# The up-bias of the second expert loop: four matmuls an item, or a spread row copied into PSUM

**Profile.** How to read it: one execution, slowest core, us unless ns; L and a number is a source line. 1 busy time by engine, 2 the same in 40 slices (tenths; PEclk the granted TensorE clock), 3 DMA queues, 4 the chain that set the end, 5 groups by cost and what they waited for, 6 DMA issues and landing times. The chain is left out here.

```text
span 2697.9 us, 38997 instructions
## 1 busy us (share of the span) xinstructions
PE 2455.0 (91%) x11864; PEld 2006.4 (74%) x11864; DVE 2165.1 (80%) x2484; ACT 1639.6 (61%) x1922; POOL 532.6 (20%) x362
## 2 busy tenths in 40 slices
PE   7987858999979998788949999999999999999994
PEld 6846646878768887677737888888888888888883
DVE  7887657999854427886468999999999999999995
ACT  3255536777744326564217777777777777777773
POOL 1213011223200003100021122222222222222220
PEclk9988868999989998999959999999999999999997
DMA  9873236999953410201238999999999999999995
GB/s 347 285 281 107 57 132 246 360 371 383 371 192 111 141 56 1 94 1 63 81 132 310 378 368 364 367 364 366 380 373 366 362 362 362 368 374 377 370 363 169
DMA packets 258910, 711.98 MB, mean 264 GB/s; under 512 B 41377, under 2 KB 74416, under 8 KB 256594
## 3 DMA queue, kind: packets, MB, share of 16 engines
q1 hardware_dynamic: 232626, 640.70, 64.0%
q0 software_dynamic: 22240, 59.81, 7.8%
q10 hardware_dynamic: 3968, 10.49, 1.0%
HBM read 691.95 MB, written 41.49 MB: 272 GB/s over the span
## 5 line engine op out<-in xcount | busy, mean ns | idle before, releaser
L51 PE MATMUL psum_all<-sb_ring_r,sb_arena_r 128*128 128x512 f32 (+1 forms) x2352 | 909.0, 386 | 0.0
L165 DVE TENSOR_TENSOR sb_ring_r<-sb_ring,sb_hi_ring_r 128x1024 fp32r<-128x1024 f32 (+1 forms) x489 | 658.7, 1397 | 124.3 <-ACT sb_hi_ring_r L156 118.5
L156 ACT ACTIVATE sb_arena_r<-sb_ring 128x1024 fp32r<-128x1024 f32 (+1 forms) x462 | 507.5, 1153 | 160.4 <-DMA sb_ring<-in_w_gu_dram 141.6
L165 DVE TENSOR_TENSOR sb_ring_r<-sb_ring,sb_arena_r 128x1024 fp32r<-128x1024 f32 (+1 forms) x462 | 594.0, 1345 | 10.8 <-ACT sb_arena_r L156 10.4
L156 ACT ACTIVATE sb_hi_ring_r<-sb_ring 128x1024 fp32r<-128x1024 f32 (+1 forms) x489 | 554.9, 1193 | 41.9 <-DMA sb_ring<-in_w_in_dram 18.2
L51 PEld LDWEIGHTS psum_all<-sb_ring_r,sb_arena_r 128*128 128x128 f32 x2352 | 447.8, 190 | 93.0
L50 PE MATMUL psum_all<-sb_hi_ring_r,sb_arena_r 128*128 128x512 f32 (+1 forms) x1304 | 497.8, 382 | 15.3 <-DVE sb_ring_r L165 5.2
L52 PE MATMUL psum_all<-sb_hi_ring_r,sb_arena_r 128*128 128x512 f32 (+1 forms) x1304 | 493.7, 379 | 0.0
L50 PE MATMUL psum_all<-sb_arena_r 128*128 128x512 f32 x1064 | 426.8, 401 | 2.5 <-DVE sb_arena_r L2424 2.5
L52 PE MATMUL psum_all<-sb_arena_r 128*128 128x512 f32 x1080 | 427.7, 396 | 0.0
L50 PEld LDWEIGHTS psum_all<-sb_hi_ring_r,sb_arena_r 128*128 128x128 f32 x1304 | 248.4, 190 | 68.5 <-issue 10.2
(11 more groups left out here) (484 smaller groups left out, 3231.8 us busy)
## 6 DMA issues: line engine op xcount, KB each, us to landing
sb_ring<-in_w_gu_dram SPq DMA_DIRECT2D x544, 512.0 KB, 6.3
sb_ring<-in_w_dn_dram SPq DMA_DIRECT2D x272, 512.0 KB, 8.5
sb_ring<-in_w_e_gate_dram SPq DMA_DIRECT2D x36, 1024.0 KB, 7.7
sb_ring<-in_w_e_up_dram SPq DMA_DIRECT2D x36, 1024.0 KB, 7.9
sb_ring<-in_w_e_down_dram SPq DMA_DIRECT2D x36, 1024.0 KB, 7.3
sb_ring<-in_w_in_dram SPq DMA_DIRECT2D x27, 1024.0 KB, 6.5
sb_arena<-in_w_ada_dram POOLq DMA_DIRECT2D x32, 512.0 KB, 5.7
sb_ring<-in_w_mod_dram SPq DMA_DIRECT2D x16, 1024.0 KB, 8.3
```

The costliest lines, as they stand in the source:

```text
L51: eng.matmul(out, a[0], b[1], start=False, stop=False)
L156: act.activation(s.hi[c % len(s.hi)], s.raw[c % len(s.raw)], ACT.Copy).then_inc(s.hi_made, 1)
L165: dve.tensor_tensor(s.lo[c % len(s.lo)], s.raw[c % len(s.raw)], s.hi[c % len(s.hi)].bitcast(F32), ALU.subtract).then_inc(s.lo_made, 1)
```

**Starting point.**

| | before |
|---|---|
| median of 3 runs | 2695.45 us (2695.42 to 2698.83) |
| the profiled execution | span 2697.9 us |
| TensorE busy | 2455.0 us, 91% |
| VectorE busy | 2165.1 us, 80% |
| ScalarE busy | 1639.6 us, 61% |
| GpSimd busy | 532.6 us, 20% |
| HBM traffic over the span | 272 GB/s |
| second expert loop, first to last bias matmul | 1418.5 to 2635.0 us |

**Task.**

```python
def moe_ffn(h, w_router, b_router, w_gu, b_gu, w_dn, b_dn):
    ...                                    # top 4 of 32 experts, tokens sorted into blocks of 128
    def expert_block(args):                # D_FF = 1024, SWIGLU_LIMIT = 7.0, SWIGLU_ALPHA = 1.702
        xe, e = args
        gu = xe @ w_gu[e] + b_gu[e]        # 128x1024 @ 1024x2048, bias row of 2048
        x_glu = jnp.minimum(gu[:, :D_FF], SWIGLU_LIMIT)
        x_lin = jnp.clip(gu[:, D_FF:], -SWIGLU_LIMIT, SWIGLU_LIMIT)
        act = (x_lin + 1) * (x_glu * jax.nn.sigmoid(SWIGLU_ALPHA * x_glu))
        return act @ w_dn[e] + b_dn[e]
    yb = lax.map(expert_block, (xb, block_e))
    ...                                    # weighted scatter-add back to the tokens
```

**Patch.** GpSimd spreads the bias row of an item over the 128 partitions, in two halves of 1024 columns, and ScalarE copies each half from there into the PSUM banks ahead of the product; the products then accumulate onto it. The sync engine loads the row of each item, two items at a time in turn, in place of one load of the whole table. For the first item GpSimd spreads the row (2048 columns) at the end of the routing stage and VectorE copies it into PSUM. The bias matmuls and the selectors that VectorE made for them are gone, and `split3` passes on a flag that has no effect on the chip's work.

```diff
@@ -42,14 +42,15 @@
 ROWS_AT = 24700
 ROUTE_AT = 8192
 SKIP = 4096
+BIAS_AT = 22528
 CONTEXT_BANKS = (4, 5, 6, 0)
-def split3(eng, out, a, b, start, stop):
-    eng.matmul(out, a[0], b[0], start=start, stop=False)
-    eng.matmul(out, a[0], b[1], start=False, stop=False)
-    return eng.matmul(out, a[1], b[0], start=False, stop=stop)
+def split3(eng, out, a, b, start, stop, seeded=False):
+    eng.matmul(out, a[0], b[0], start=start, stop=False, skip_group_check=seeded)
+    eng.matmul(out, a[0], b[1], start=False, stop=False, skip_group_check=seeded)
+    return eng.matmul(out, a[1], b[0], start=False, stop=stop, skip_group_check=seeded)
 def chain(eng, sem):
@@ -1793,6 +1794,7 @@
     R.ahead_landed = [nc.alloc_semaphore(name=f"{name}_ahead{i}") for i in range(chunks_ahead(m))]
     R.y_ready = nc.alloc_semaphore(name=f"{name}_y_ready")
     R.bias_landed = nc.alloc_semaphore(name=f"{name}_bias_landed")
+    R.row_landed = [nc.alloc_semaphore(name=f"{name}_row_landed{i}") for i in range(2)]
     biased = m.bias is not None
     columns = 2 * NI if biased else NI
     with stage(nc) as ctx:
@@ -1840,12 +1842,13 @@
                 for t in range(TT):
                     sp.dma_start(k.pair[32 * t:32 * t + m.experts].rearrange("p a d -> p (a d)"), b_down
                                  ).then_inc(R.bias_landed, 16)
-                sp.wait_ge(s.logits, 1)
-                for half in range(2):
-                    sp.dma_start(k.rows[32 * half:32 * half + m.experts].rearrange("p a d -> p (a d)"), b_up
-                                 ).then_inc(R.bias_landed, 16)
             sp.wait_ge(s.items, 1)
             e = sp.value_load(R.expert_i[0:1, 0:1], min_val=0, max_val=E - 1)
+            if biased:
+                sp.wait_ge(s.logits, 1)
+                for i in range(2):
+                    row = e if i == 0 else sp.value_load(R.expert_i[0:1, 1:2], min_val=0, max_val=E - 1)
+                    sp.dma_start(bias_row(k, i), b_up[bass.ds(row, 1)]).then_inc(R.row_landed[i], 16)
             raw = pieces([k.ring[:, i, :] for i in range(SLOTS)], m.split)
             for c, src in enumerate(first_chunks(m, e)):
                 sp.dma_start(raw[c].rearrange("p (a b) -> p a b", a=src.shape[1]), src).then_inc(R.ahead_landed[c], 16)
@@ -1866,6 +1869,9 @@
                 for r in range(top):
                     pool.tensor_scalar(slot_hot[:, t * top + r, :], k.iota[:], slot_f[:, t, r:r + 1], None,
                                        ALU.is_equal).then_inc(s.slot_hot, 1)
+            if biased:
+                pool.wait_ge(R.row_landed[0], 16)
+                pool.partition_broadcast(bias_wide(k), bias_row(k, 0))
         @block.tensor
         def _(pe):
@@ -2052,6 +2058,16 @@
     return (up_chunks(m, e, m.gate) + up_chunks(m, e, m.up))[0:chunks_ahead(m)]
+def bias_row(k, parity):
+    return k.rows[32 * parity:32 * parity + 1].rearrange("p a d -> p (a d)")
+def bias_wide(k):
+    return k.arena[:, BIAS_AT:BIAS_AT + 2 * D]
 Experts = namedtuple("Experts", "width experts top gate up down row_view bias down_bias swiglu whole x y context split")
@@ -2092,14 +2108,12 @@
     ysb = take(D).rearrange("p (h n) -> p h n", h=2)
     idx, to_row = take(1).bitcast(I32), take(1).bitcast(I32)
     if biased:
-        bias_hl = take(m.bias[0].shape[1], True)
-        bias_raw = k.rows[0:64].rearrange("p a d -> p (a d)")
-        sel_up = [take(P, True) for _ in range(2)]
+        seeds = [bias_wide(k)[:, half * m.width:(half + 1) * m.width] for half in range(2)]
         b_down, comb_t = k.pair.rearrange("p a d -> p (a d)"), take(P)
         first_y = [prod, h, take(D), take(D)]
     more_hi = [take(CHUNK, True) for _ in range(SLOTS - HI_SLOTS)]
-    assert at[0] <= ARENA
+    assert at[0] <= (BIAS_AT if biased else ARENA)
     FIRST = SLOTS * SPLIT
     UP, YB, TB = 0, 4, 6
@@ -2117,8 +2131,8 @@
     with stage(nc) as ctx:
         s = sems(nc, ctx, name, "idx", "to_row", "settled", "gathered", "x_turned", "x_whole", "x_hi", "x_lo", "part_read",
-                 "scaled", "line_done", "sig", "h_part", "h_turned", "h_hi", "h_lo", "y_put", "y_stored", "bias_hi",
-                 "bias_lo", "bias_zero", "sel_up", "comb_turned", "comb_read", "y_summed", "y_made", "finished")
+                 "scaled", "line_done", "sig", "h_part", "h_turned", "h_hi", "h_lo", "y_put", "y_stored", "bias_wide",
+                 "seeded", "comb_turned", "comb_read", "y_summed", "y_made", "finished")
         ss = stream_sems(nc, ctx, name, k, offset=FIRST, more_hi=more_hi, split=SPLIT)
         ss.ahead, ss.ahead_landed = chunks_ahead(m), R.ahead_landed
@@ -2155,11 +2169,17 @@
                 for p in (1, 2):
                     j = 2 * i + p
                     with sp.If(j < n):
+                        if biased:
+                            sp.wait_ge(s.bias_wide, 2 * j - 1)
+                            sp.dma_start(bias_row(k, (p + 1) % 2), m.bias[0][bass.ds(expert(j + 1), 1)]
+                                         ).then_inc(R.row_landed[(p + 1) % 2], 16)
                         e = expert(j)
                         up(e, m.gate, -nB, PER, j)
                         down(expert(j - 1), nA - nB, PER, j)
                         up(e, m.up, nA, PER, j)
             down(expert(n - 1), -nB, PER, n)
+            if biased:
+                sp.wait_ge(s.bias_wide, 2 * n)
             then.sync(sp, PER * n)
         @block.gpsimd
@@ -2193,17 +2213,33 @@
                                             oob_is_err=False).then_inc(s.y_stored, 16)
+            def widen(half, j, parity, count):
+                pool.wait_ge(R.row_landed[parity], 16 * count)
+                pool.wait_ge(s.seeded, 2 * j - 1 + half)
+                pool.sem_inc(s.settled, 1)
+                row = bias_row(k, parity)[:, half * m.width:(half + 1) * m.width]
+                pool.partition_broadcast(seeds[half], row).then_inc(s.bias_wide, 1)
+                pool.wait_ge(s.bias_wide, 2 * j - 1 + half)
             pool.sem_inc(s.y_put, 1)
             pool.dma_start(m.y[4 * T:4 * T + P, 0:TT], k.token[:]).then_inc(s.y_stored, 16)
             gather(0, True)
             gather(1)
             if biased:
+                pool.wait_ge(s.gathered, 32)
+                widen(0, 1, 1, 1)
+                widen(1, 1, 1, 1)
                 pool.wait_ge(R.y_ready, 16 * TT)
             with pool.Fori(0, PAIRS) as i:
                 for p in (1, 2):
                     j = 2 * i + p
                     with pool.If(j < n):
                         gather(j + 1)
+                        if biased:
+                            pool.wait_ge(s.gathered, 16 * j + 32)
+                            widen(0, j + 1, (p + 1) % 2, i + 2)
+                            widen(1, j + 1, (p + 1) % 2, i + 2)
                         scatter(j - 1)
             scatter(n - 1)
             pool.wait_ge(s.y_stored, 16 * n + 16)
@@ -2240,10 +2276,7 @@
                         before()
                     w = chunk_halves(pe, k, ss, c, m.width, per, j)
                     if i == 0 and biased:
-                        for b in range(BANKS):
-                            at_col = (BANKS * half + b) * 512
-                            pe.matmul(k.psum[:, UP + BANKS * half + b, :], sel_up[p], bias_hl[:, at_col:at_col + 512],
-                                      start=True, stop=False)
+                        pe.wait_ge(s.seeded, 2 * j + half + 1)
                     for kk in range(KPC):
                         kd = KPC * i + kk
                         for b in range(BANKS):
@@ -2254,7 +2287,7 @@
                                 ins = pe.matmul(out, xw[p][:, kd, :], raw, start=kd == 0 and not biased, stop=kd == KD - 1)
                                 continue
                             ins = split3(pe, out, (x_hi[p][:, kd, :], x_lo[p][:, kd, :]), [x[:, kk, cols] for x in w],
-                                         kd == 0 and not biased, kd == KD - 1)
+                                         kd == 0 and not biased, kd == KD - 1, biased)
                     ins.then_inc(ss.chunk_used, 1)
             def down(j, c0, per, jj):
@@ -2277,7 +2310,7 @@
                     ins = pe.transpose(k.psum[0:m.experts, YB, t * P:(t + 1) * P], k.comb[:, t, :], k.ident[:])
                 ins.then_inc(s.comb_turned, 1)
                 pe.wait_ge(s.comb_read, TT)
-                pe.wait_ge(R.bias_landed, 96)
+                pe.wait_ge(R.bias_landed, 64)
                 for hf in range(2):
                     for t in range(TT):
                         rows = slice(32 * t, 32 * t + m.experts)
@@ -2290,10 +2323,6 @@
             if biased:
                 pe.wait_ge(s.y_made, TT)
             pe.wait_ge(s.x_lo, 1)
-            if biased:
-                pe.wait_ge(s.bias_zero, 1)
-                pe.wait_ge(s.bias_lo, 1)
-                pe.wait_ge(s.sel_up, 1)
             up(0, 0, 0, 0, 0)
             pe.wait_ge(s.gathered, 32)
             for kk in range(KD):
@@ -2307,8 +2336,6 @@
```

(31 more changed lines are left out.)

**After the run.** Run time went up by 0.9%.

The changed kernel takes 2722.07 us (median of four runs, 2718.07 to 2725.47) beside 2697.14 us of the kernel before on the same chip: 1.009 times as long, 95% interval 1.0078 to 1.0102. It is slower by about 25 us. The profiled execution has a span of 2723.7 us where it was 2697.9.

A forecast was written before the change was run, and what follows sets the result against it. It took VectorE, held up by GpSimd's spreads, to replace TensorE as the expert loop's bound: 2695 us before, plus 46 (1.4 us times 33 items), plus 8 for the start, gives 2749; predicted 2745 us, range 2670 to 2850.

The forecast's parts named there:

- the loop was bound by TensorE, with VectorE close behind: Second expert loop before the change: TensorE busy all the time from 2000 us on, VectorE 190.3 of 200 us.
- The four bias matmuls an item: Second expert loop: removing 136 matmuls at 0.23 us saves 31 us of TensorE time; an item falls from 36.3 to 35.4.
- the start would cost 8 us: End of routing stage: first bias row must land and be spread, some 3 and 5 us, 8 us together.
- a spread blocks VectorE's lowerings: Second expert loop: two GpSimd spreads an item hold up VectorE's SBUF-to-SBUF work, making VectorE the bound at about 37.7 us.
- 1.5 us of blocking for each: Second expert loop: each of two 128x1024 spreads an item blocks VectorE 1.5 us, adding 3.0 us an item.
- the 0.5 us at which the prediction let TensorE stay the bound: Rival, expert loop: each spread blocks VectorE under 0.5 us, TensorE stays bound, about 2675 us; chance of faster 0.33.
- the fill of 0.96 us: GpSimd operation of the spread's size in the earlier profile, lower of two durations behind the 1.5 us.
- the two-input operation of 2.4 us: GpSimd's 128x1024 SBUF-to-SBUF elementwise operation in the earlier profile; beside it a VectorE operation took 2.38 us, median 0.55.
- The handovers were taken as 0.5 us: Second expert loop: remaining handovers raise an item from VectorE's 37.2 us to about 37.7.
- Two ScalarE copies, which fit in its idle 24%: Second expert loop: two added ScalarE copies of 1.0 us an item fit in its idle time (busy 152.4 of 200 us).

**Why the prediction was right in its main mechanism and too high by 23 us.**

The change made the kernel slower by 25 us (2722.07 after 2697.14). The main cause is that GpSimd's two spreads an item hold VectorE up, by 1.9 us an item, so that VectorE takes TensorE's place as the bound of the second expert loop: an item went from 36.28 to 36.83 us, 16.4 us in thirty items. A smaller part, 8 us, is the first spread, for which the routing stage has to wait. With the spreads left out of the loop and everything else kept (each item then takes the row of item 1), the kernel took 2675.43 us and an item 35.31 us, against 2722.07 and 36.83.

Point by point:

- That the loop was bound by TensorE, with VectorE close behind: right. TensorE was busy 200 of 200 us and VectorE 190.3. The four bias matmuls an item were forecast to be worth 0.9 us (36.3 to 35.4). Without the spreads an item fell from 36.28 to 35.31, by 0.97.
- That the start would cost 8 us: right in size, but by luck. It was put down to 3 us for the row's load and 5 us for its spread, two guesses that no row stood behind. The row's load cost nothing, as the row had been asked for 13 us before GpSimd was free for it. In its place the trace has GpSimd idle for 9.1 us behind its set-up for the spread, which the prediction did not have at all, and 2.3 us for the spread of 2048 columns; the rest of the stage hid about 3 of these. With the first row spread by a DMA instead, the kernel took 2713.80 us, 8.3 less.
- That a spread blocks VectorE's lowerings (its remainder steps, with both operands in SBUF): right. They went from 1220 to 1372 ns in the group beside which the spreads run, back to 1216 without the spreads, and up to 1479 with each spread done twice (2769.65 us). The Trainium skill has this in "SBUF — State Buffer", section "Who interferes with whom": GpSimd and VectorE share one pair of ports, and the lock on it is exclusive, not a sharing of bandwidth. The trace agrees: four lowerings take 4.62 us alone and 6.41 to 6.56 us beside two spreads in nearly every item, while VectorE's read of PSUM, which ran beside a spread in the kernel with doubled spreads, took 1.21 us there as elsewhere.
- The step that failed is the size of that term, "1.5 us of blocking for each". It is 0.93 in the mean: 12 x 0.156 us over two spreads. It is still well above the 0.5 us at which the prediction let TensorE stay the bound. Of the two durations that the 1.5 us was taken between, the fill of 0.96 us came close, and the two-input operation of 2.4 us did not. A spread beside lowerings shows 1.87 us, which fits two engines that take turns: four lowerings alone start 1.13 us apart, the blocking adds 0.97, and the 2.10 us of these is the distance from spread to spread (1.87 and a pause of 0.23). Taken with 0.93 the sum was: 34.5 - 0.3 + 1.9 = 36.1 us of VectorE's work, and 0.5 us for handovers gives 36.6, against 36.83 measured. By this the whole time is 2695 + 33 x 0.3 + 8 = 2713 us, 9 below the measured one: the blocking term, too large, had covered for terms that were too small.
- The handovers were taken as 0.5 us and are 0.66, all in one place: ScalarE puts a copy of 1.02 us into PSUM between reading the turned activations and rounding the next half-chunk, and VectorE waits for the rounding. "Two ScalarE copies, which fit in its idle 24%" was said of busy time alone. With the copies cut to 32 of 1024 columns an item took 36.11 us and the kernel 2699.35 us, 22.7 us less. That is nearly as much as the whole loss, but only because VectorE had become the bound; without the spreads the same gap (21.3 us in 32 items) cost nothing.

With each spread done twice an item took 1.30 us more, and not another 1.9. In 16 of 29 items the fourth spread ran beside VectorE's read of PSUM and cost nothing, so that only three held lowerings up, by 0.97 us each; in the others the first spread began shortly before the lowerings. This is read from the items of the trace, and no run moved the spreads to test it.

**What to carry to other kernels.**

Before work is moved to an idle engine, ask which engine it shares something with, and how much slack that one has: here VectorE had about 1.8 us of idle time an item and got 0.3 more with the selector gone, and 1.9 us of blocking with a gap of 0.66 us is 0.5 more than that, as measured (36.28 to 36.83). The 0.97 us that TensorE was relieved of bought nothing, since VectorE then set the pace. Size a blocking term by an operation of the same size that runs alone (here the fill, 0.96 us, in this one case), since a duration next to a busy neighbour holds its own waiting too. Look also at what stands beside the operation: a spread beside a lowering cost 0.97 us, one beside VectorE's read of PSUM nothing. A GpSimd operation of a new kind wants its first use where no stage has to wait for it.

**What the runs showed of the hardware that was not expected.**

- The first use of the spread costs GpSimd a set-up. From the instruction MODIFY_POOL_CONFIG, which stands ahead of it, to the start of the spread it was 8.9 us at the end of the routing stage (1402.0 to 1410.9), 8.5 to 8.9 in the three other kernels that have it there, and 5.8 us in the expert stage (1419.5 to 1425.3, with the first row spread by a DMA). The Trainium skill, "GPSIMD Engine Reference", section 2.1 on instruction dispatch, gives about 6 us, counted from this instruction, for the first call to code that has just been loaded. The expert stage agrees with it; the routing stage is 3 us longer, and no run shows why. The DMA engines were busy throughout most of the longer one (share 1.03 from 1401.7 to 1408 us) and not in the shorter (0.39), but whether that is the reason was not tested.
- The blocking is mutual: a spread of 1024 columns took 1.30 us where it could start ahead of VectorE's lowerings, and 1.87 us in the median, in which lowering and spread take turns. A spread that lies wholly beside lowerings costs VectorE 0.97 us (four lowerings went from 4.62 to 6.56 us beside two, to 7.53 beside three), about the length of the 0.96 us fill of that size.
